# The mixer's output projection in two passes over its contraction, the first between the steps of the last heads

### Which function is being tuned?

```python
def hybrid_mixer(h, w_in, ...):
    c_q, c_kv, k_idx, w_idx, qkv, z, beta_raw, a_raw = _split(h @ w_in, HY_IN_SIZES)
    o_a = dsa_attention(c_q, c_kv, k_idx, w_idx, ...)          # 8 heads x 128
    o_b = gated_deltanet(qkv, z, beta_raw, a_raw, ...)         # 8 heads x 128
    return jnp.concatenate([o_a, o_b], axis=-1) @ w_out        # (272, 2048) @ (2048, 2048)

# in reference(), for each layer
u = hybrid_mixer(u, ...)
h = h + rmsnorm(u, mix_norm_post[layer])
u = swiglu(rmsnorm(h, ffn_norm_pre[layer]), ...)
h = h + rmsnorm(u, ffn_norm_post[layer])
```

### What was edited?

The sixteen chunks of the contraction are cut in two sets. `EARLY_K` are DSA heads 0 to 4 and GDN heads 0 to 6, `LATE_K` are DSA heads 5 to 7 and GDN head 7. The first pass makes for each of the 16 output tiles the product of the twelve early chunks, with weight pieces of 1536 columns; these products lie between the steps of the last heads on TensorE, their weight splits between the heads' steps on ScalarE and VectorE, and VectorE copies each result to the new buffer `u_part`, which takes the place of `x_lo`. The second pass makes the four late chunks of each tile, four tiles to a piece, and VectorE adds `u_part`. The weights are laid out on the host in two arrays to suit.

```diff
--- before.py
+++ after.py
@@ -64,8 +64,8 @@
 
     table, at = {}, [0, 0, 0]
     for name, *sizes in (
-            ("latent", 8, 16, 8), ("mixer", 6 * HEADS + 2, 11 * HEADS + 8, 6 * HEADS + 8),
-            ("mix_out", 16, 32, 16),
+            ("latent", 8, 16, 8), ("mixer", 6 * HEADS + 18, 11 * HEADS + 40, 6 * HEADS + 24),
+            ("mix_out", 4, 16, 16),
             ("up0", 2 * HALF, 4 * HALF, 2 * HALF), ("down0", 32, 64, 16),
             ("up1", 2 * HALF, 4 * HALF, 2 * HALF), ("down1", 32, 64, 16),
             ("ret_in", 12 * HEADS, 24 * HEADS, 12 * HEADS), ("ret_out", 32, 64, 16),
@@ -94,9 +94,36 @@
 def dsa_at(a):
 
     if isinstance(a, int) and a > HEADS - LAG:
-        d = a - (HEADS - LAG)
-        return 52 + 2 * d, 103 + 3 * d, 58 + 2 * d, 26 + d
+        return LAST_AT[f"dsa{a}"]
     return 6 * a + 22, 11 * a + 48, 6 * a + 28, 3 * a + 11
+
+
+EARLY_K = [0, 1, 2, 3, 4, 8, 9, 10, 11, 12, 13, 14]
+LATE_K = [5, 6, 7, 15]
+EARLY_W = len(EARLY_K) * P
+
+
+def last_table():
+
+    table, piece, sig, tile = {}, *dsa_at(HEADS - LAG)[:3]
+    free = {}
+    for name in (["dsa5"] + [f"mix{n}" for n in range(4)] + ["dsa6"] + [f"mix{n}" for n in range(4, 8)]
+                 + ["dsa7"] + [f"mix{n}" for n in range(8, 16)]):
+        table[name] = (piece, sig, tile, piece // 2)
+        if name.startswith("dsa"):
+            free[piece], free[piece + 1] = (sig + 1, sig + 1), (sig + 3, sig + 3)
+            piece, sig, tile = piece + 2, sig + 3, tile + 2
+        else:
+            free[piece] = (sig + 1, sig + 2)
+            piece, sig, tile = piece + 1, sig + 2, tile + 1
+    for b in range(4):
+        table[f"late{b}"] = (piece, sig, tile, piece // 2)
+        free[piece] = (sig + 2, sig + 4)
+        piece, sig, tile = piece + 1, sig + 4, tile + 4
+    return table, free
+
+
+LAST_AT, SLOT_FREE = last_table()
 
 
 class Steps:
@@ -123,6 +150,9 @@
 
         h = sb("h", [P, KC, T])
         x_hi = sb("x_hi", [P, KC, T], F32R)
+        with ExitStack() as mixed:
+
+            u_part = sb("u_part", [P, KC, T], F32, mixed)
         x_lo = sb("x_lo", [P, KC, T], F32R)
         u = sb("u", [P, KC, T])
         raw = sb("raw", [P, 2, 16 * P])
@@ -360,12 +390,12 @@
             with sp.Fori(0, HEADS - LAG) as i:
                 load_dsa(i)
                 load_head(i + LAG)
-            for i in range(HEADS - LAG, HEADS):
+            for i, n0, n1 in ((5, 0, 4), (6, 4, 8), (7, 8, 16)):
                 load_dsa(i)
-            base = st["mix_out"][0]
-            with sp.Fori(0, 8) as i:
-                for s in range(2):
-                    load(s, FULL, a["w_mix_out"][ds1(2 * i + s)], base + 2 * i + s)
+                for n in range(n0, n1):
+                    load(n % 2, EARLY_W, a["w_mix_early"][n], LAST_AT[f"mix{n}"][0])
+            for b in range(4):
+                load(b % 2, FULL, a["w_mix_late"][b], LAST_AT[f"late{b}"][0])
 
             def ffn(layer):
                 for half in range(2):
@@ -381,7 +411,7 @@
 
             ffn(0)
 
-            sp.wait_ge(products, st["mix_out"][1] + 32)
+            sp.wait_ge(products, st["up0"][1])
             sp.dma_start(rope[:], a["rope"]).then_inc(const1_in, 16)
             sp.dma_start(lg[:], a["log_gamma"]).then_inc(const1_in, 16)
             base = st["ret_in"][0]
@@ -844,58 +874,111 @@
                 mixer_body(i + 3, i + 2, i + 1, i)
 
 
-            g, d = HEADS - 1, HEADS - LAG
-            dsa_q(d)
+            def mix(n, k0, k1):
+
+                piece, _, tile, _ = LAST_AT[f"mix{n}"]
+                if k0 == 0:
+                    open_tile(piece, tile)
+                last = multiply(ps[:, tile % 2, 0:T], piece % 2, k0, k1 - k0, lambda k: y_hi[:, EARLY_K[k0 + k]],
+                                lambda k: y_lo[:, EARLY_K[k0 + k]], k0 == 0, k1 == len(EARLY_K), piece=piece)
+                if k1 == len(EARLY_K):
+                    last.then_inc(products, 1)
+
+            g = HEADS - 1
+            dsa_q(5)
             out_sum(g - 1)
-            dsa_kv(d)
+            dsa_kv(5)
             gdn_sums(g)
             gdn_spread(g, g - 1)
-            dsa_logits(d)
+
+            pe.wait_ge(FV.sem, FV.after("y_lo", g - 2))
+            mix(0, 0, 4)
+            dsa_logits(5)
+            mix(0, 4, 8)
             gdn_scores(g)
+            mix(0, 8, 10)
             gdn_turn(g)
+
+            pe.wait_ge(FV.sem, FV.after("y_lo", g - 1))
+            mix(0, 10, 12)
+            mix(1, 0, 3)
             gdn_tm0(g)
-            dsa_turn(d)
+            mix(1, 3, 6)
+            dsa_turn(5)
+            mix(1, 6, 9)
             gdn_y(g, 1)
-            dsa_attend(d)
+            mix(1, 9, 12)
+            dsa_attend(5)
+            mix(2, 0, 4)
             gdn_z(g, 1)
-            dsa_end(d)
-            dsa_q(d + 1)
+            mix(2, 4, 8)
             gdn_y(g, 2)
-            dsa_kv(d + 1)
+            mix(2, 8, 12)
             gdn_z(g, 2)
+            mix(3, 0, 4)
             gdn_y(g, 3)
-            dsa_logits(d + 1)
+            mix(3, 4, 8)
             gdn_z(g, 3)
+            mix(3, 8, 12)
+            dsa_end(5)
+            dsa_q(6)
             gdn_y(g, 4)
+            dsa_kv(6)
             gdn_z(g, 4)
+            mix(4, 0, 4)
             gdn_y(g, 5)
-            dsa_turn(d + 1)
+            mix(4, 4, 8)
+            dsa_logits(6)
             gdn_z(g, 5)
+            mix(4, 8, 12)
             gdn_y(g, 6)
-            dsa_attend(d + 1)
+            mix(5, 0, 4)
             gdn_z(g, 6)
-            dsa_end(d + 1)
-            dsa_q(d + 2)
+            mix(5, 4, 8)
             gdn_w(g)
+            mix(5, 8, 12)
             gdn_v(g, 0)
-            dsa_kv(d + 2)
+            mix(6, 0, 4)
+            dsa_turn(6)
             gdn_o(g, 0)
+            mix(6, 4, 8)
             gdn_v(g, 1)
-            dsa_logits(d + 2)
+            mix(6, 8, 12)
             gdn_o(g, 1)
+            mix(7, 0, 4)
+            dsa_attend(6)
             gdn_v(g, 2)
+            mix(7, 4, 8)
             gdn_o(g, 2)
-            dsa_turn(d + 2)
+            mix(7, 8, 12)
             out_sum(g)
-            dsa_attend(d + 2)
-
-            def ready_y(k):
-                if k == 0:
-                    pe.wait_ge(DV.sem, DV.after("y_lo", HEADS - 1))
-                if k == HEADS:
-                    pe.wait_ge(FV.sem, FV.after("y_lo", HEADS - 1))
-
-            out_proj("mix_out", 1, KC, FULL, lambda k: y_hi[:, k], lambda k: y_lo[:, k], 0, 1, ready_y)
+            dsa_end(6)
+            dsa_q(7)
+            dsa_kv(7)
+            mix(8, 0, 4)
+            dsa_logits(7)
+            mix(8, 4, 12)
+            mix(9, 0, 12)
+            dsa_turn(7)
+            mix(10, 0, 12)
+            dsa_attend(7)
+            for n in range(11, KC):
+                mix(n, 0, 12)
+
+            pe.wait_ge(DV.sem, DV.after("y_lo", HEADS - 1))
+            pe.wait_ge(FV.sem, FV.after("y_lo", HEADS - 1))
+            for b in range(4):
+                piece, _, tile, _ = LAST_AT[f"late{b}"]
+                for t in range(4):
+                    if t % 2 == 0:
+                        pe.wait_ge(lo_ready, 2 * piece + 1 + t // 2)
+                    pe.wait_ge(drained, tile + t - 1)
+                    multiply(ps[:, t % 2, 0:T], piece % 2, 4 * t, 4, lambda k: y_hi[:, LATE_K[k]],
+                             lambda k: y_lo[:, LATE_K[k]]).then_inc(products, 1)
+            pe.wait_ge(summed, KC * 2)
+
+            pe.wait_ge(r_ready, 1)
+            mm(ps[:, BK_SUM, 0:T], ones[:], sq_sum[:, 0:T], True, True).then_inc(totalled, 1)
 
             def ffn(layer, norm):
                 t0 = FROM[norm]
@@ -1364,55 +1447,95 @@
             with act.Fori(0, HEADS - LAG) as i:
                 mixer_body(i + 3, i + 2, i + 1, i)
 
-            g, d = HEADS - 1, HEADS - LAG
-            split_dsa(d, 1, 4 * P)
+            def split_last(name, width, parts=(0, 1), second=0):
+
+                piece = LAST_AT[name][0] + second
+                for p in parts:
+                    if p >= len(halves(width)):
+                        continue
+                    cut, count = halves(width)[p]
+                    if p == 0:
+                        act.wait_ge(piece_in[piece % 2], 16 * (piece // 2 + 1))
+                    act.wait_ge(products, SLOT_FREE[piece - 2][p])
+                    nc.scalar.activation(w_hi[:, piece % 2, cut], raw[:, piece % 2, cut], ACT.Copy
+                                         ).then_inc(hi_ready, count)
+
+            g = HEADS - 1
+            split_dsa(5, 1, 4 * P)
             gdn_square(g)
-            split_dsa(d, 2, 4 * P)
+            split_last("mix0", EARLY_W)
             out_ln(g - 1)
             gdn_ln(g)
             out_rnorm(g - 1)
             gdn_rnorm(g)
-            dsa_values(d)
+            dsa_values(5)
             gdn_decayed(g)
             gate_of(g, g - 1)
             out_y(g - 1)
             gdn_decmat(g)
-            dsa_exp(d)
-            dsa_probs(d)
-            split_dsa(d + 1, 1, 4 * P)
```

(166 more changed lines are left out.)

### What did one profiled run look like?

The page is one execution under the profiler, slowest core; times in us unless marked ns, Lnnn a source line. Parts: engine busy times, 40 slices in busy tenths (PEclk is TensorE's granted clock), DMA queues, the critical chain, the costliest instruction groups (busy, mean ns, idle before and its releaser), DMA issues.

```text
span 3129.5 us, 62817 instructions
## 1 busy us (share of the span) xinstructions
PE 3025.2 (97%) x24039; PEld 2954.1 (94%) x24039; DVE 1721.8 (55%) x2456; ACT 1347.7 (43%) x1947; POOL 210.8 (7%) x229
## 2 busy tenths in 40 slices
PE   8899998989999999999999999999989999999997
PEld 7879997989999999999999999999989999999997
DVE  4787674465554455544655455544456555455545
ACT  5445554443333333334444444444334443444443
POOL 0011110020000000001200000000010000000002
PEclk9899998999999999999999999999999999999998
DMA  5213221334445545445344444443544555555554
GB/s 197 95 48 115 89 95 58 135 121 174 174 170 167 186 172 176 168 164 182 133 155 160 161 157 152 160 160 136 188 174 138 185 188 176 198 177 188 183 175 138
DMA packets 76919, 482.41 MB, mean 154 GB/s; under 512 B 8869, under 2 KB 11301, under 8 KB 30512
## 3 DMA queue, kind: packets, MB, share of 16 engines
q1 hardware_dynamic: 76784, 481.21, 44.3%
q0 software_dynamic: 64, 0.21, 0.0%
HBM read 479.29 MB, written 2.10 MB: 154 GB/s over the span
## 4 chain that ended last, share of the span: by engine, by line
PE 92%; DVE 4%; ACT 2%; issue 1%; DMA 0%; POOL 0%; DVEq 0%; POOLq 0%; SPq 0%; ACTq 0%
PE ps L414 92%; DVE w_lo L1521 0%; ACT w_hi L996 0%; DVE w_lo L1611 0%; PE ps L931 0%; DVE bias L1734 0%; DVE conv_acc L1640 0%; PE ps L603 0%; DVE r_post L1531 0%; DVE bias L1748 0%; POOL h L2182 0%; DVE kq L1647 0%; DMA raw<-in_w_latent 0%; DMA raw<-in_w_heads 0%; DVE top L1746 0%
## 5 line engine op out<-in xcount | busy, mean ns | idle before, releaser
L414 PE MATMUL ps<-x_hi,w_hi 128*128 128x272 f32 (+1 forms) x4992 | 1460.8, 293 | 8.2 <-DVE x_lo L1562 5.5
L414 PE MATMUL ps<-x_hi,w_lo 128*128 128x272 f32 (+1 forms) x4992 | 1429.2, 286 | 0.0
L414 PE MATMUL ps<-x_lo,w_hi 128*128 128x272 f32 (+1 forms) x4992 | 1425.5, 286 | 0.0
L1521 DVE TENSOR_TENSOR w_lo<-raw,w_hi 128x1024 fp32r<-128x1024 f32 (+2 forms) x944 | 1030.8, 1132 | 398.5 <-ACT w_hi L996 397.0
L996 ACT ACTIVATE w_hi<-raw 128x1024 fp32r<-128x1024 f32 (+1 forms) x938 | 882.0, 974 | 517.4 <-PE ps L414 415.0
L414 PEld LDWEIGHTS ps<-x_hi,w_hi 128*128 128x128 f32 x4992 | 943.8, 189 | 35.4 <-DVE x_lo L1562 14.8
L414 PEld LDWEIGHTS ps<-x_lo,w_hi 128*128 128x128 f32 x4992 | 942.8, 189 | 2.1
L414 PEld LDWEIGHTS ps<-x_hi,w_lo 128*128 128x128 f32 x4992 | 944.1, 189 | 0.0
L414 PE MATMUL ps<-mid_hi,w_hi 128*128 128x256 f32 (+1 forms) x1920 | 547.4, 285 | 6.0 <-DVE mid_lo L2067 6.0
L414 PE MATMUL ps<-mid_hi,w_lo 128*128 128x256 f32 (+1 forms) x1920 | 546.9, 285 | 0.0
L414 PE MATMUL ps<-mid_lo,w_hi 128*128 128x256 f32 (+1 forms) x1920 | 545.7, 284 | 0.0
(11 more groups left out here) (243 smaller groups left out, 2218.5 us busy)
## 6 DMA issues: line engine op xcount, KB each, us to landing
raw<-in_w_up SPq DMA_DIRECT2D x176, 1024.0 KB, 4.9
raw<-in_w_ret_in SPq DMA_DIRECT2D x96, 1024.0 KB, 4.9
raw<-in_w_down SPq DMA_DIRECT2D x128, 704.0 KB, 4.1
raw<-in_w_heads SPq DMA_DIRECT2D x32, 1024.0 KB, 4.9
raw<-in_w_ret_out SPq DMA_DIRECT2D x32, 1024.0 KB, 4.9
raw<-in_w_mix_out SPq DMA_DIRECT2D x16, 1024.0 KB, 4.9
raw<-in_w_latent SPq DMA_DIRECT2D x8, 1024.0 KB, 4.9
raw<-in_w_dsa SPq DMA_DIRECT2D x16, 256.0 KB, 2.6
```

The source lines that it names most:

```text
L414: return nc.tensor.matmul(o, lhs, rhs, start=start, stop=stop)
L1521: V.tensor_tensor(w_lo[:, slot, cut], raw[:, slot, cut], w_hi[:, slot, cut], ALU.subtract).then_inc(lo_ready, count)
```

### How long did it take before?

| | before |
|---|---|
| median time | 3128.3 us |
| span of the profiled execution | 3129.5 us |
| PE busy | 3025.2 us (97%) |
| DVE busy | 1721.8 us (55%) |
| ACT busy | 1347.7 us (43%) |
| HBM read | 479.29 MB, 154 GB/s over the span |

### What did the forecast say?

Heads' small ScalarE and VectorE steps bound the first stretch, TensorE the projection. 129 us of matmuls plus 15 us of losses (7, 5, 3) make 144 against 168 us, a gain of 24: 3104 us, from 3093 to 3115.

### Faster or slower?

Change in run time: -0.32%.

The changed kernel takes 3118.4 us (median of 5 executions, 3115.6 to 3120.4), beside 3128.2 us for the kernel before (median of 5, 3126.5 to 3129.1). The ratio is 0.9968, 95% interval 0.9957 to 0.9980. It is 9.8 us faster; the forecast was 24 us, with a range of times that ended at 3115 us.

What follows compares the result with a forecast made beforehand.

Steps and rivals of the forecast that it cites:

- TensorE's idle time and low clock in the heads' stretch can be filled: Last heads, 68.5 us at clock 0.72: 576 of 768 projection matmuls move into the gaps; ceiling of the gain 39 us.
- 12 us of idle time are left in the first pass: 7 us at the last delta head's preparation, lengthened some 4 us by splits, and 5 us at later hand-overs to wide pieces.
- 3 us for a lower clock and for the short late tiles: Loss of 3 us counted on top of the matmuls' time in the two stretches, heads and output projection.
- The added copies and additions on VectorE lie behind matmuls: In the two stretches, VectorE's new copies and additions were taken to be hidden behind matmuls; no time counted for them.
- 1059 matmuls at 0.122 us each are 129 us, and with 15 us of losses 144: Both stretches after the change: matmuls at the undisturbed weight-matmul price plus losses, 144 us against 168, a gain of 24 us.
- 168 us before: Heads' stretch of 68.5 us plus output projection of 99.5 us in the kernel before, the base of the forecast gain.
- The strongest way to the other side: Splits waiting for weight slots delay the heads' steps; 40 us or more given back, about 3136 us; slower had chance 0.03.

Runs made afterwards that it cites:

- the second trace: The changed kernel run again, nothing edited: 3117.5 us (median of 6), ratio 0.9968 to the kernel before.
- the first pair of traces: First traces of the kernel before and of the changed kernel, both unedited; medians 3128.2 and 3118.4 us.
- the second pair: Both kernels traced again, nothing edited: kernel before 3130.4 us for the traced execution, changed kernel 3117.5 us (median of 6).

### Why was the prediction wrong: the gain is there, but the late pass lost 10 to 12 us where 3 were counted?

**The main cause of the outcome.** The change lets TensorE work on the mixer's output projection while the last heads take their small steps on ScalarE and VectorE. Before, the heads' stretch took 66 to 68.5 us for some 291 matmuls, with TensorE idle for 15.5 us at a clock of 0.72 to 0.75, and 768 matmuls of projection followed in 99 us. After, the heads and 576 of those matmuls (the first pass, over the chunks of the contraction that are ready early) together take 115 us at full clock, with 4.8 us idle. With the remaining 192 matmuls (the late pass) the two stretches take 150 to 151 us, where they took 165 to 168. That is a gain of 15 to 17 us in place, and 9.8 us between the medians of the whole kernel.

**The main cause of the miss.** The late pass takes 34.7 to 36.3 us for 192 matmuls. VectorE has two tasks in it: it adds each late tile to what the first pass left, which reads the tile out of its bank of PSUM (the memory that TensorE writes its results to), and it makes the low part of the next weight piece by two subtractions (the split). With nothing but VectorE's order changed there, so that the additions of a piece's first two tiles stand ahead of the two halves of the next piece's split and not behind both, the pass takes 24.2 us and the kernel 3106.8 us in place of 3117.5, 10.7 us less. With the old order and four PSUM banks in place of two the pass takes 24.1 us and the kernel 3108.8 us. So the loss was TensorE held by a bank that VectorE had not read, because both halves of a weight split (2.36 us, begun some 1.9 us after the last matmul of the piece before) stood ahead of the addition.

Point by point:

- *TensorE's idle time and low clock in the heads' stretch can be filled.* Right. The granted clock went from 0.72 to 1.00.
- *The weight splits lengthen the chains of the heads; 12 us of idle time are left in the first pass.* Right in kind, too high in size: TensorE was idle for 4.8 us. The preparation of the last delta head grew from 10.2 to 12.6 us, by 2.4 us and not by 4, and TensorE waited 1.4 us for its end where 7 us were counted; the longest wait for a split was 1.2 us.
- *3 us for a lower clock and for the short late tiles.* This is the step that failed. The late pass took 12.1 us more than the 24.2 us that it takes undisturbed: 6.7 us in four waits for the addition, and about 5 us for the clock, as a mean of 0.86 over 36.3 us is 5.1 us short of full clock. In the second trace the waits were 6.7 us again and the mean clock 0.90, 3.5 us short, and the pass was 1.6 us shorter. With either edit both losses were gone.
- *The added copies and additions on VectorE lie behind matmuls.* Wrong for the additions, and this is the sentence behind the failed term. An addition is only 0.44 us, and 16 of them are 7 us beside 24 us of matmuls. But a late tile lasts 1.5 us, two banks give TensorE only one tile of lead, and the two halves of a split ahead of the addition are longer than that. The Trainium skill says in "PSUM — Partial Sum Buffer", section "Engine vs sequencer instructions", that the queues of VectorE and ScalarE are strictly first in, first out. The trace agrees: an addition whose tile was done at about 612.3 us began at 614.96 us, when the split in front of it had run.
- *1059 matmuls at 0.122 us each are 129 us, and with 15 us of losses 144.* The price was too low. It came from 82 matmuls counted in 10 us, and such a count takes in those that only reach over its edges; from start to start the matmuls of 272 columns take 0.126 us. TensorE was busy for 110.3 us in the first pass and needs 24.2 us for the late pass, together 134.5 us, 5.5 us more than 129. The idle time was put 7.2 us too high. That these two errors nearly cancel is luck, and what is left of the miss in these two stretches is the late pass.
- *168 us before.* The 168 us were read from one execution; in a second trace the same two stretches took 164.9 us. About 3 us of the forecast gain hung on that one execution.
- *The strongest way to the other side: the splits stand in order ahead of other work and hold TensorE for over 2 us for each of twenty pieces.* The mechanism was real, and it did reach up to 2.8 us at a time, but only in the four late pieces, and there it was an addition that stood behind a split, not a step of the heads. The 3136 us given for this case are 32 us above the forecast of 3104, and fit 40 us given back only if 8 us of the counted losses are part of them.

What stays open: of the 15 to 17 us gained in the two stretches, 9.8 us are seen between the medians. In the first pair of traces the changed kernel was 17.1 us ahead at the first matmul of the feed-forward part and lost 4.6 us behind it, of which 2.8 us lie in the retention output projection with its norm and 1.3 us in the last down projection. In the second pair it gained 14.9 us up to that matmul, counted from the start of the heads' stretch, and lost nothing behind it, but it had come to that stretch 3.2 us later than in its own first trace (492.2 us beside 489.0). Both executions of the kernel before that were traced were slower than its usual ones (about 3131 us by the span of the first, 3130.4 us for the second, beside 3125.5 to 3129.0 us in nine others). So two executions of one kernel differ by some 3 us in single parts, which is about the size of the remainder, but no run splits it up: whether the last down projection's 1.3 us are the change's own is not shown.

### What carries over to other kernels?

When a wide product is cut into shorter ones, compare the length of a tile with what stands ahead of its read in the reader's queue: with two banks the read has to be done before the next tile ends. Here tiles went from 6 us to 1.5 us while a split stayed at two halves of 1.2 us, and moving the read ahead of the split was worth about as much (10.7 us) as the change itself (9.8 us). A loss that shows far from the change, in a stage that it doesn't touch, should be looked for in a second trace of the kernel before, ahead of any explanation.

### What did the runs show of the hardware that was not expected?

Matmuls of 256 columns in one and the same unedited loop (the retention output projection), at full clock, run at 118.7 ns from start to start in some executions and at 120.0 ns in others (160 us held 1350 and 1335 of them). In the last down projection one execution of the kernel before changed over from 118.7 to 120.0 ns within the stage, and all four traces with the change ran at 120.1 to 120.5 ns up to its last round and at 118.7 ns in that. Matmuls of 272 columns in the first layer's down projections ran at 126.06 ns in every trace. The cause is open.
